# A two-layer hybrid attention and mixture-of-experts trunk: where layer 2's first modulation part is summed, and the order of the rounds' table

### What is the reference?

```python
mod = silu(c) @ w_ada[l] + b_ada[l]            # w_ada[l]: 1024 x 6144, one row of c
sh1, sc1, g1, sh2, sc2, g2 = split(mod, 6)
h = x * (1.0 + sc1) + sh1
u, q_lat, kv_lat, k_rope = split(h @ w_in[l])  # 1024 x 960
pooled = causal_pool_mixer(u, w_pool[l], pool_scale[l])
attn = mla_mixer(q_lat, kv_lat, k_rope, ...)   # 6 heads, causal
mixed = concat([pooled, attn]) @ w_out[l]
x = layer_norm(alpha * x + g1 * mixed)
h = x * (1.0 + sc2) + sh2
ffn = swiglu_shared(h) + routed_moe(h)         # 64 experts of 1024x256, top 8
x = layer_norm(alpha * x + g2 * ffn)
```

### What does the change do?

- Second layer's part 0 is loaded during the first layer's attention and mix (next_tiles, into the four tiles' buffers of the other parts) and summed on VectorE in next_part: five tiles ahead of the first block's norm statistics, three between the first block's normalise and the second block's statistics. The first four loads stand ahead of the stores of the modulation in the queue, the other four behind them. TensorE turns the sum into columns before the second block's transposes; VectorE puts them into modl under the routing.
- First layer's part 0 chunks are summed on VectorE instead of TensorE, one sum of 128x512 for each of the eight k.
- Two of the eight gate tiles (part 1) are summed earlier, before the wait on the pooling product; part 2's matmuls are spread among the scores; w_out is loaded in two halves, behind tiles 4 and 5 and behind 6 and 7.
- After routing, VectorE computes the table of rounds before the gates; TensorE does half of the shared down projection and the transposes of the gathered input before it waits for the gates. shmid and kabove lie in acc0.

```diff
 ADA_BUFS = 4
-ADA_JOBS = ((None, 0, 8), (None, 16, 24))
+ADA_JOBS = ((None, 0, 8), (None, 24, 32))
+NEXT_JOB = 16
 CHUNKS = 4
...
         gslot = moe(1)
-        shmid = hTb[:, 0:4, :].rearrange("p k n -> p (k n)").rearrange("p (k t) -> p k t", k=FT)
+        shmid = acc0[:, 3 * 512:4 * 512].rearrange("p (k t) -> p k t", k=FT)
         rbias = moe(E)
...
         grec = rt(914, NT)
-        kabove = temp[0:1, 512:512 + E * (T // QUAD_UNIT)].rearrange("p (e k) -> p e k", e=E)
+        kabove = acc0[0:1, 0:E * (T // QUAD_UNIT)].rearrange("p (e k) -> p e k", e=E)
         kweighted = temp[0:1, 1160:1160 + E]
...
+def next_tiles(kts):
+    for kt in kts:
+        n = NEXT_JOB + kt
+        sp.wait_ge(ada_used[n % ADA_BUFS], n // ADA_BUFS + 1)
+        src = w_ada[1:2, kt * P:(kt + 1) * P, 0:ADA_W]
+        sp.dma_start(ada_at[n % ADA_BUFS], src.rearrange("a p n -> p (a n)")).then_inc(ada_landed[n % ADA_BUFS], 16)
...
         for ck in range(CHUNKS):
-            if ck == CHUNKS - 1:
-                load_w_in(0, 2 * ck, 2 * ck + 2, ck)
             for half in range(2):
                 kts = slice(half * KT // 2, (half + 1) * KT // 2)
                 for h in range(2):
                     first = h * D + ck * CHUNK_W // 2
                     src = w_ada[0:1, :, first:first + CHUNK_W // 2].rearrange("a (k p) n -> p (a k) n", p=P)
                     sp.dma_start(p0_chunk(ck)[:, kts, h, :], src[:, kts, :]).then_inc(p0_landed[2 * ck + half], 16)
-            if ck < CHUNKS - 1:
-                load_w_in(0, 2 * ck, 2 * ck + 2, ck)
+            load_w_in(0, 2 * ck, 2 * ck + 2, ck)
         sp.dma_start(band_sb, band_dram).then_inc(s["band_in"], 16)
...
         ada_bias(0, 2)
-        for dst, src in ((g2_col, lay(ln2_g, 0)), (b2_col, lay(ln2_b, 0))):
-            sp.dma_start(dst, src.rearrange("a (k p) -> p (a k)", p=P)).then_inc(s["cols2_in"], 16)
     else:
         quads, used = btab_value(sp, NROUNDS - 1), btab_value(sp, NROUNDS)
-        sp.wait_ge(s["gu_done"], quads)
-        passed(sp)
-        def next_tiles(kts):
-            for kt in kts:
-                src = w_ada[1:2, kt * P:(kt + 1) * P, 0:ADA_W]
-                sp.dma_start(next_p0[kt], src.rearrange("a p (g n) -> p (a g) n", g=4)).then_inc(p0_landed[kt], 16)
-        next_tiles((0, 1, 3, 7))
-        ada_bias(1, 1)
-        ada_bias(1, 2)
-        sp.wait_ge(s["acc0_zeroed"], 2)
-        sp.dma_start(acc0[0:P:32, 0:512], b_ada[1:2, 0:ADA_W].rearrange("a (g n) -> (a g) n", g=4)).then_inc(s["acc0_bias_in"], 16)
         sp.wait_ge(s["down_done"], quads * 2)
         passed(sp)
-        next_tiles((2, 4, 5, 6))
         load_w_in(1, 5, 8, 3)
         sp.wait_ge(s["gath_done"], (used + 1) * 2)
         passed(sp)
         load_w_in(1, 0, 3, 0)
         load_w_in(1, 3, 5, 1)
         sp.wait_ge(s["layer_ready"], 1)
+        ada_bias(1, 1)
+        ada_bias(1, 2)
         vectors(1)
         sp.dma_start(band_sb, band_dram).then_inc(s["band_in"], 16)
         load_uq(1)
         load_pool(1)
-        sp.wait_ge(s["p0_done"], CHUNKS + 1)
         load_ukv(1)
         ada_tiles(1, 1, (0, 1, 2, 3))
     sp.wait_ge(s["proj_done"], (l + 1) * NT)
     if l:
         sp.wait_ge(s["x2_ready"], NT)
-    sp.dma_start(wout3, lay(w_out, l).rearrange("a (k p) n -> p (a k) n", p=P)).then_inc(s["wout_in"], 16)
+    def load_w_out(first, end):
+        src = lay(w_out, l).rearrange("a (k p) n -> p (a k) n", p=P)
+        sp.dma_start(wout3[:, first:end, :], src[:, first:end, :]).then_inc(s["wout_in"], 16)
     sp.dma_start(router3, lay(w_router, l).rearrange("a (p k) e -> p (a k) e", k=KT)).then_inc(s["router_in"], 16)
     row(lng_row, lay(ln1_g, l), s["rows1_in"])
     row(lnb_row, lay(ln1_b, l), s["rows1_in"])
-    ada_tiles(l, 1, (4, 5, 6, 7))
+    ada_tiles(l, 1, (4, 5))
+    load_w_out(0, 4)
+    ada_tiles(l, 1, (6, 7))
+    load_w_out(4, 8)
     ada_tiles(l, 2, (0, 1, 2, 3))
...
     sp.wait_ge(s["scores_done"], (l + 1) * H)
+    if l == 0:
+        sp.wait_ge(s["acc0_zeroed"], 2)
+        sp.dma_start(acc0[0:1, :], b_ada[1:2, 0:ADA_W]).then_inc(s["acc0_bias_in"], 16)
+        next_tiles((0, 1, 2, 3))
     store_mod(l, 1)
...
     sp.dma_start(rbias, lay(router_bias, l).to_broadcast([P, E])).then_inc(s["rbias_in"], 16)
+    if l == 0:
+        for dst, src in ((g2_col, lay(ln2_g, 0)), (b2_col, lay(ln2_b, 0))):
+            sp.dma_start(dst, src.rearrange("a (k p) -> p (a k)", p=P)).then_inc(s["cols2_in"], 16)
+    if l == 0:
+        next_tiles((4, 5, 6, 7))
     sp.wait_ge(s["pv_ready"], (l + 1) * H)
     sp.dma_start(gate_w(3), lay(w_sh_gate, l).rearrange("a (p k) f -> p (a k) f", k=KT)).then_inc(s["sh_landed"], 16)
     sp.dma_start(up_w(3), lay(w_sh_up, l).rearrange("a (p k) f -> p (a k) f", k=KT)).then_inc(s["sh_landed"], 16)
     sp.dma_start(down_w(3), lay(w_sh_down, l).rearrange("a (k p) d -> p (a k) d", p=P)).then_inc(s["sh_landed"], 16)
+    if l == 0:
+        for n in range(NEXT_JOB + 4, NEXT_JOB + 7):
+            sp.wait_ge(ada_used[n % ADA_BUFS], n // ADA_BUFS + 2)
     for half in range(2):
...
         turn_x(1)
-        def sum_chunk(c):
-            for kt in range(KT):
-                if kt % 4 == 0:
-                    pe.wait_ge(p0_landed[2 * c + kt // 4], 32)
-                g = kt % 4
-                last = mm(ps[32 * g:32 * g + 32, 6, :], c32v[:, kt, :],
-                          p0_chunk(c)[:, kt].rearrange("p h n -> p (h n)"), start=kt < 4, stop=kt >= 4)
-            last.then_inc(s["p0_done"], 1)
         def turn_chunk(c):
-            pe.wait_ge(s["p0_evicted"], c + 1)
+            pe.wait_ge(s["p0_done"], c + 1)
             for i in range(2):
                 for h in range(2):
                     at_col = c * CHUNK_W + h * CHUNK_W // 2 + i * P
                     last = mm(ps[:, 7, h * KT + 2 * c + i:h * KT + 2 * c + i + 1], acc0[:, at_col:at_col + P],
-                              one_of_32, start=True, stop=True)
+                              ones[:, 0:1], start=True, stop=True)
             last.then_inc(s["p0_columns"], 1)
-        sum_chunk(0)
-        keep_busy(7, 1)
+        keep_busy(6, 4)
         turn_chunk(0)
...
-        for kt in range(KT):
-            pe.wait_ge(p0_landed[kt], 48)
-            for g in range(4):
-                last = mm(ps[32 * g:32 * g + 32, 6, :], c32v[:, kt, :], next_p0[kt][:, g, :],
-                          start=kt == 0, stop=kt == KT - 1)
-        last.then_inc(s["p0_done"], 1)
         turn_x2(0)
-        pe.wait_ge(s["p0_evicted"], CHUNKS + 1)
-        for i in range(4):
-            last = mm(ps[:, 7, i:2 * KT:4], acc0[:, i * P:(i + 1) * P], one_of_4, start=True, stop=True)
-        last.then_inc(s["p0_columns"], 1)
         for j in range(NT):
...
     modulation(l, 2, (2,))
-    modulation(l, 2, (3,))
     for h in range(H):
         if h + 1 < H:
             turn_probs(h + 1)
-        if h < 4:
-            modulation(l, 2, (4 + h,))
+        if h < 5:
+            modulation(l, 2, (3 + h,))
         pe.wait_ge(s["PT_ready"], l * H + h + 1)
         v = [v3[:, j, h * VH:(h + 1) * VH] for j in range(NT)]
         mm(ps[:, h, 0:P], v[0], PT[:, h % 2, 0:P], start=True, stop=True)
         mm(ps[:, h, P:2 * P], v[0], PT[:, h % 2, P:2 * P], start=True, stop=False)
         mm(ps[:, h, P:2 * P], v[1], PT[:, h % 2, 2 * P:3 * P], start=False, stop=True).then_inc(s["pv_done"], 1)
-    pe.wait_ge(s["wout_in"], (l + 1) * 16)
+    pe.wait_ge(s["wout_in"], (l + 1) * 32)
     pe.wait_ge(s["pv_ready"], (l + 1) * H)
...
     mix(1, 1)
-    keep_busy(0, 4)
+    if l == 0:
+        pe.wait_ge(s["p0_done"], CHUNKS + 1)
+        for i in range(2 * KT):
+            last = mm(ps[:, 1, P0_COL + i:P0_COL + i + 1], acc0[:, i * P:(i + 1) * P], ones[:, 0:1], start=True, stop=True)
+        last.then_inc(s["p0_columns"], 1)
+    else:
+        keep_busy(0, 4)
     turn_normed(1)
...
     gather(1)
-    pe.wait_ge(s["gates_ready"], l + 1)
-    passed(pe)
-    turned(b0)
     pe.wait_ge(s["shmid_ready"], l + 1)
     passed(pe)
     for j in reversed(range(NT)):
         if j == 0:
+            pe.wait_ge(s["G_ready"], (b0 + l + 1) * 2)
+            passed(pe)
+            turn_gathered(b0, 0)
+            turn_gathered(b0, 1)
+            pe.wait_ge(s["gates_ready"], l + 1)
+            passed(pe)
+            turned(b0)
             pe.wait_ge(s["order_read"], l + 1)
...
     last.then_inc(s["sh_free"], 1)
-    pe.wait_ge(s["G_ready"], (b0 + l + 1) * 2)
-    passed(pe)
-    turn_gathered(b0, 0)
-    turn_gathered(b0, 1)
     pe.wait_ge(s["table_ready"], l + 2)
...
         pool.wait_ge(s["mod1_summed"], 1)
-        eng.memset(acc0[:, 0:512], 0.0).then_inc(s["acc0_zeroed"], 1)
+        eng.memset(acc0[:, :], 0.0).then_inc(s["acc0_zeroed"], 1)
     first = B0 if l == 0 else last
...
+    def gate_part(kts):
+        for kt in kts:
+            n = ADA_JOBS[l][1] + kt
+            buf, tile = n % ADA_BUFS, ada_at[n % ADA_BUFS]
+            dve.wait_ge(ada_landed[buf], (n // ADA_BUFS + 1) * 16)
```

(112 more changed lines are left out.)

### What did one profiled run look like?

One profiled execution on the slowest core, in us unless ns is written; L12 is line 12 of the kernel. 1 busy time (PEld: TensorE's weight loads), 2 busy tenths in 40 slices (PEclk: granted clock), 3 DMA queues, 4 the chain that ended last, 5 costly groups with the idle time before them and its releaser, 6 DMA issues.

```text
span 1346.1 us, 28300 instructions
## 1 busy us (share of the span) xinstructions
PE 1249.5 (93%) x9451; PEld 775.8 (58%) x9451; DVE 453.0 (34%) x1074; ACT 249.5 (19%) x518; POOL 156.9 (12%) x583
## 2 busy tenths in 40 slices
PE   7979999789999999979989899999998999899995
PEld 3445565456666666646636547656665666566563
DVE  1264542213323222222345537223321223222235
ACT  1213111111111111111222322111110111111113
POOL 0000021111111111111000000211110112011110
PEclk9989999989999999989989999999998999899998
DMA  9996449999999999999998951999999999989992
GB/s 323 358 388 269 181 188 422 420 421 421 422 421 421 421 420 421 421 421 371 397 398 334 382 205 47 412 417 411 421 420 421 421 421 420 420 350 396 395 408 106
DMA packets 86679, 495.83 MB, mean 368 GB/s; under 512 B 14244, under 2 KB 22452, under 8 KB 31816
## 3 DMA queue, kind: packets, MB, share of 16 engines
q1 hardware_dynamic: 86600, 494.66, 90.4%
HBM read 493.55 MB, written 1.08 MB: 367 GB/s over the span
## 4 chain that ended last, share of the span: by engine, by line
PE 80%; DMA 9%; DVE 5%; issue 3%; SPq 2%; ACT 1%; POOL 0%; DVEq 0%; POOLq 0%; ACTq 0%
PE ps L999 29%; PE ps L1021 14%; PE ps L931 8%; PE ps L1042 7%; PE ps L864 4%; PE ps L647 4%; DMA ring<-in_w_ada 4%; PE ps L941 4%; DMA ring<-in_w_exp_gate 4%; DMA w<-in_w_ada 2%; PE ps L887 2%; DVE acc L1427 1%; PE ps L967 1%; PE ps L1014 1%; PE ps L947 1%
## 5 line engine op out<-in xcount | busy, mean ns | idle before, releaser
L999 PE MATMUL ps<-ring,w 128*64 128x256 f32 (+1 forms) x3648 | 416.0, 387 | 2.6 <-ACT w L1185 1.8
L999 PEld LDWEIGHTS ps<-ring,w 128*64 128x64 f32 (+1 forms) x3648 | 261.5, 128 | 67.9 <-issue 15.2
L999 PE MATMUL ps<-flex,w 128*32 128x256 f32 x736 | 172.9, 395 | 38.2 <-issue 31.4
L1021 PE MATMUL ps<-ring,w 128*64 128x512 f32 (+1 forms) x912 | 207.6, 597 | 0.0
L999 PE MATMUL ps<-w 128*32 128x256 f32 x736 | 173.5, 396 | 0.0
L1612 DVE SCALAR_TENSOR_TENSOR w<-ps,w 128x256 f32<-128x256 f32 x57 | 27.6, 484 | 395.0 <-PE ps L999 395.0
L931 PE MATMUL ps<-hx,scat 128*128 128x512 f32 x472 | 138.3, 417 | 0.9 <-issue 0.9
L999 PEld LDWEIGHTS ps<-flex,w 128*32 128x32 f32 x736 | 82.0, 114 | 98.6 <-issue 57.0
L1598 DVE CAST scat<-ps 128x512 fp32r<-128x512 f32 x114 | 78.8, 691 | 159.6 <-PE ps L1021 159.6
L1179 ACT ACTIVATE w<-ps 128x512 f32<-128x512 f32 x118 | 70.5, 598 | 290.5 <-PE ps L931 290.5
L1042 PE MATMUL ps<-scat 128*128 128x512 f32 x456 | 119.1, 403 | 0.0
(11 more groups left out here) (259 smaller groups left out, 1234.1 us busy)
## 6 DMA issues: line engine op xcount, KB each, us to landing
ring<-in_w_exp_gate SPq DMA_DIRECT2D x88, 1024.0 KB, 20.1
ring<-in_w_exp_up SPq DMA_DIRECT2D x88, 1024.0 KB, 23.4
ring<-in_w_exp_down SPq DMA_DIRECT2D x88, 1024.0 KB, 24.0
ring<-in_w_ada SPq DMA_DIRECT2D x30, 1024.0 KB, 11.6
flex<-in_w_exp_gate SPq DMA_DIRECT2D x20, 1024.0 KB, 15.7
w<-in_w_exp_gate SPq DMA_DIRECT2D x20, 1024.0 KB, 18.6
flex<-in_w_exp_up SPq DMA_DIRECT2D x20, 1024.0 KB, 18.5
w<-in_w_exp_up SPq DMA_DIRECT2D x20, 1024.0 KB, 22.2
```

Of the source, the lines that this page charges most:

```text
L999: last = mm(ps[unit * g:unit * g + unit, bank, 0:F], hTb[:, kt, unit * g:unit * g + unit], weights(k)[:, kt, :], start=kt == 0, stop=kt == ...
L1021: last = mm(ps[unit * g:unit * g + unit, bank, :], midT[:, f, unit * g:unit * g + unit], down_w(k)[:, f, half * 512:(half + 1) * 512], sta ...
```

### What were the times without the change?

| | before |
|---|---|
| time, median of 3 runs | 1345.84 us (1345.63 to 1350.34) |
| profiled execution, its own time | 1347.88 us |
| span of the profile | 1346.1 us |
| granted TensorE clock, mean | 0.972 |
| TensorE busy | 1249.5 us (93%) |
| VectorE busy | 453.0 us (34%) |
| ScalarE busy | 249.5 us (19%) |
| GpSimd busy | 156.9 us (12%) |
| DMA | 495.83 MB, mean 368 GB/s, 90.4% of 16 engines' span |
| window 60 to 80 us (first layer, after its projection) | DMA share 0.90, 297 GB/s |
| window 140 to 160 us (first layer's mix) | DMA share 0.47, 197 GB/s; VectorE busy 8.61 us |
| window 160 to 180 us (first layer's router) | DMA share 0.21, 80 GB/s |
| window 860 to 880 us (second layer's experts) | DMA share 1.01, 421 GB/s |

### What did the forecast say?

The prediction took the layer boundary to be bound by DMA, not arithmetic. Its terms, 10 + 2 + 3 + 4 - 3 = 16 us, with a little more from the clock, gave 1328 us, range 1319 to 1339.

### Faster or slower?

The kernel needs nearly the same time, 0.43% less.

The changed kernel took 1343.62 us (median of 13 runs, 1341.73 to 1345.04), beside 1349.39 us of the kernel before in the same comparison: a ratio of 0.9957, with a 95% interval of 0.9943 to 0.9971. It is faster by 0.43%, where 1.3% was forecast. In the changed kernel TensorE is busy 1241.1 us, VectorE 491.9 us, the DMA moves the same 495.83 MB.

A forecast was written before the change was run, and what follows sets the result against it.

The forecast's parts named there:

- The second layer's projection starts 10 us earlier once its eight tiles are gone from the boundary: Layer boundary: without the eight w_ada tiles, the projection starts near 680.3 instead of 690.29; 10 us saved.
- The clock falls less often at the boundary: Layer boundary: a clock that falls less often gives a little more than the 16 us sum; no separate size.
- The DMA stretch behind the projection keeps its bytes and moves forward as a whole: Second layer, 717 to 771 us: full of DMA, moves forward whole; earlier gate sums and split w_out give perhaps 2 us.
- The table of rounds ahead of the gates gives about 3 us in both layers together: Behind the routing: the table skips the gates, 1.75 us a layer; expert loads start on it; about 3 us in both layers.
- The first layer's early part gains about 4 us: First layer: first sum moves to VectorE, projection ends some 6 us earlier, DMA dip at 60 to 80 us shrinks; about 4 us.
- The eight sums on VectorE cost 3 us in the first layer's mix: First layer's mix: eight sums, 19 us, mostly hidden; the last three (7 us) precede the second norm; 3 us delay.
- the way to a slower kernel: First layer: stores and row loads behind 4 MB of tiles plus five sums hold the first norm; 15 us lost, 1353 us; slower 0.03.

The follow-up runs named there:

- the changed kernel's second comparison: The changed kernel itself, unedited, run again beside the first three follow-up edits: 1342.45 us, ratio 0.9953 to the kernel before.

### Why was the prediction wrong?

The forecast was 1328 us with a range of 1319 to 1339; measured were 1343.6. The direction was right, the size was not: the sum of the terms was a gain of about 16 us, and the two profiles show 4.3. As ratios to the kernel before, the forecast was 0.987 (0.980 to 0.995) and the measurement 0.9957. Ratios are the safer measure here, since the kernel before read 1345.8 us when the forecast was made and 1348 to 1349 in the later comparisons.

**The main cause of the small result is two losses by the order of loads in SyncE's one queue.** They are shown by undoing them: with the fifth of the eight moved sums placed behind the first norm instead of ahead of it the kernel took 1337.2 us, with w_out loaded ahead of the waiting tiles 1339.7, where the changed kernel beside them took 1342.5. With both it took 1333.8 in a later comparison, a ratio of 0.9900, which is inside the forecast range. That is 8.6 us less by the medians, and about 7 by the ratios (0.9953 and 0.9900). The traces give each loss its share: the stretch with the fifth sum is 6.7 us shorter when that is moved, the stretch with w_out 4.2, and both shortenings are there with both repairs in.

Point by point, each term of the sum against the stretch of the two profiles in which it lies:

- *The second layer's projection starts 10 us earlier once its eight tiles are gone from the boundary.* Right: from VectorE's first operation behind the last scatter to the projection it went from 18.1 to 7.9 us.
- *The clock falls less often at the boundary, which gives a little more* (about 2 us, from the 1330 of the sum to the 1328 forecast). Wrong in sign, and put in without a number of its own. The granted clock at the projection's start is 0.50, and its first 24 matmuls take 11.2 instead of 9.9 us, 1.3 us more. Before, part 0's matmuls ran just ahead of the projection and the clock was 1.00; after, TensorE had stood idle for 6.3 us. The Trainium skill ("TensorE: Matmul & The Clock Gate", section "What's actually happening") has the clock set by how busy TensorE has been recently. By that rule the projection starts slower once those matmuls are gone, and the trace agrees; no run puts them back, so their absence as the cause is argued and not shown.
- *The DMA stretch behind the projection keeps its bytes and moves forward as a whole, and the new places of the gate sums and of w_out give 2 us more.* This step was wrong, in sign too: the way from projection to mix became 5.4 us longer, 1.3 by the clock just told and about 4 by the order of loads. I read a DMA share of 0.98 as "bound by bytes" and took over the length. The bytes were the same, but w_out's 4 MB were what kept the DMA engines busy from the projection's end until VectorE had summed the first tiles. The change put w_out behind tiles that wait for exactly these sums; in the first 10 us from the projection's end the DMA moved 186 GB/s where it had moved 335. With w_out put ahead again it moved 338, and the way from projection to mix was 88.0 us instead of 92.2. From the projection's end to the mix that is 59.6 us, 1.9 less than the 61.4 of before; so the 2 us may well be in the earlier gate sums, which no run separates. The Trainium skill ("DMA: Bandwidth & Descriptors", section "Anatomy of one DMA — SWDGE (gpsimd) path") states that DMA engines do not wait on semaphores and that the wait is held on the issuing sequencer. The trace agrees: SyncE issued tile 4 at 718.62, 7.1 us behind the projection's end, and w_out's first half behind it.
- *The table of rounds ahead of the gates gives about 3 us in both layers together.* Right: with VectorE's old order put back the table came 1.76 us later in the first layer and 1.75 in the second, relative to the split ahead of it, and the kernel took 4.0 us more. The stretches in which this term lies, behind the two mixes, gained 0.9 and 2.8 us.
- *The first layer's early part gains about 4 us: its projection ends some 6 us earlier, and the DMA fills its dip at 60 to 80 us.* Right in size, in part by luck: the projection ended 3.5 us earlier (54.4 instead of 57.9), and the mix starts 3.5 us earlier (123.5 instead of 127.0). The dip did go (a DMA share of 1.03 where it was 0.90), but from projection to mix it is 69 us as before. No run isolates what moving the chunk sums to VectorE gave by itself.
- *The eight sums on VectorE cost 3 us in the first layer's mix, because the last three stand before the second norm.* Mis-sized, and for the wrong reason: the loss was 7.7 us (from the mix's start to the end of the second normalise 32.5 us before, 40.2 after), and about 1 us of it is left when the fifth sum stands behind the first norm (33.5). I asked when the sums run and not when their tiles can arrive. Four tiles fill the four buffers ahead of the stores of the modulation; the fifth is issued behind the stores, the first of which takes 7.5 us behind up to 3 MB of tiles. It landed at 141.0, VectorE idled 8.4 us for it ahead of the first norm, and TensorE idled 5.9 us in the mix and came back at half clock. The danger had been named in the prediction as the way to a slower kernel, with 15 us, but not put into the sum; about half of it came.

So the step that failed was in both places the same: durations were added up, and the program order of the one queue that feeds them was not walked through. These two terms came out at -5.4 (1.3 of it the clock) and -7.7 us where +2 and -3 had been put in, which is all of the 12 us between the sum and the profiles; the other stretches are within 1 us of their terms. What is left open: from 705 to 710 us, before the projection's end, the DMA engines moved nothing, also with w_out put ahead (0 GB/s from 710 to 715), and no run tries to fill this gap.

### What carries over to other kernels?

Where loads wait for buffers in one in-order issuing queue, put every load that waits for nothing ahead of them: the share of 0.98 before said that bytes bound in that order of the queue, and in another order they did not. When a sum over tiles is threaded through a critical engine, place no more of it ahead of a critical step than there are buffers, since the next tile's arrival, not the sum's 2.35 us, is what the step then waits for. When matmuls are moved away from just ahead of a critical stretch, look at the granted clock there: here part of the gain went to a slower one.

### What did the runs show of the hardware?

- A gap of 5.3 to 5.9 us on TensorE cost more than itself. In the four profiled executions with this gap in the first layer's mix (three kernels) the first transposes behind it ran at half speed, and the same 16 matmuls of 128x512 took 7.8 to 8.6 us instead of 7.03. The windows of the changed kernel's second comparison, in the gap and behind it (columns as in the windows above, the clock behind the five engines; 0.50 is half speed):

```profile
145.00:150.00 5.00, 0.84 (x2) 0.01 (x1) 4.26 (x7) 0.11 (x1) 0.00 (x0) 0.87 1.02 428
150.00:155.00 5.00, 3.71 (x11) 2.68 (x12) 4.71 (x4) 3.11 (x10) 0.00 (x0) 0.50 1.00 415
```

- The granted clock also fell once without a long gap on TensorE. Before, eight matmuls of 128x512 (3.60 us) stood ahead of the first layer's last transposes, which then took 1.16 us at a granted clock of 1.00. The change put 32 matmuls of 128x1 (3.63 us) in their place; the granted clock, 1.00 from 155 to 160 us, was 0.52 in the transposes behind them (0.50 us idle), which took 1.97 us. From these transposes to the shared expert's last 16 matmuls it was 18.2 us before and 19.5 after.

- An 8 KB store issued behind up to three 1 MB loads on the same queue took 7.49 us; the next one, issued when the queue was empty, took 1.66 us, and the first one of the kernel before, also with little ahead of it, 1.7 us. The Trainium skill ("DMA: Bandwidth & Descriptors", section "Queues, rings and completion order") states that each DMA engine consumes the descriptors in ring order. By that rule a small store waits for the large loads issued before it, and the trace agrees.
